# The down projection in plain float32 on two column tiles

## The edit

Each unit of `w_down` is multiplied straight from `raw`, in plain float32, and GpSimd's product goes in plain float32 into `fdn`. There is no high or low half of the down weights or of their activations. Of the two 128-row pieces of a unit, piece 0 is summed in output rows 0 to 63 and piece 1 in rows 64 to 127, which are added at the end as before. The last unit has the same order of quarters as the others.

```diff
-        both = t1h[:, 0:o1].rearrange("p (k r) -> p k r", k=KF)
+        fdn = flat_xs[:, 0:KF * OWN].rearrange("p (k r) -> p k r", k=KF)
...
             def product(i):
 
                 pool.wait_ge(f_silu, i + 1)
-                G.tensor_tensor(fs[:, i % 2, :, :], cv[:, i % 2, 0:2, :], cv[:, i % 2, 2:4, :],
+                G.tensor_tensor(fdn[:, 2 * i:2 * i + 2, :], cv[:, i % 2, 0:2, :], cv[:, i % 2, 2:4, :],
                                 ALU.mult).then_inc(f_prod, 1)
-                pool.wait_ge(f_prod, i + 1)
-                fhi = both[:, 2 * i:2 * i + 2, 0:OWN]
-                st.link(G.tensor_copy(fhi, fs[:, i % 2, :, :]))
-                G.tensor_tensor(both[:, 2 * i:2 * i + 2, OWN:2 * OWN], fs[:, i % 2, :, :], fhi.bitcast(F32),
-                                ALU.subtract).then_inc(f_lo, 1)
...
             def hi_to(last):
 
-                while nxt[0] <= min(last, NU - 1):
+                while nxt[0] <= min(last, U_DOWN - 1):
...
             def lo_to(last):
 
-                while nxt[0] <= min(last, NU - 1):
+                while nxt[0] <= min(last, U_DOWN - 1):
...
             for d in range(KF // 2):
                 u = U_DOWN + d
                 last = d == KF // 2 - 1
-                wait_lo(pe, u)
                 if d == 0:
                     for c in range(2):
                         pe.wait_ge(wide_free[c], 1)
-                pe.wait_ge(f_lo, d + 1)
-                order = [(kk, c) for kk in range(2) for c in range(2)]
-                for kk, c in sorted(order, key=lambda at: at[1]) if last else order:
-                    if u >= HALVED and (kk, c) == ((0, 1) if last else (1, 0)):
-                        wait_lo(pe, u, 1)
-
-                    k, part, o = 2 * d + kk, 2 * c + kk if last else 2 * kk + c, wide[:, c, :]
-                    opens = d == 0 and kk == 0
-                    if not opens:
-                        MM(o[0:OWN, :], both[:, k, 0:OWN], weights(u, part, 0, W, unit), start=False, stop=False)
-                    ins = MM(o, both[:, k, :], weights(u, part, 0, W, high), start=opens, stop=last and kk == 1)
-                    if opens:
-                        MM(o[0:OWN, :], both[:, k, 0:OWN], weights(u, part, 0, W, unit), start=False, stop=False)
-
-                        MM(o[0:OWN, :], ident[0:ROWS, HALO:ROWS], hh[:, c * W:(c + 1) * W], start=False, stop=False)
-                    if last and kk == 1:
+                if u < HALVED:
+                    pe.wait_ge(loaded[u % LOADS], 16 * (u // LOADS + 1))
+                pe.wait_ge(f_prod, d + 1)
+                for c in range(2):
+                    if u >= HALVED:
+                        if c == 0:
+                            pe.wait_ge(half_in[u - HALVED], 16)
+                        else:
+                            pe.wait_ge(loaded[u % LOADS], 16 * (u // LOADS + 1))
+                    for kk in range(2):
+                        ins = MM(wide[kk * OWN:(kk + 1) * OWN, c, :], fdn[:, 2 * d + kk, :],
+                                 weights(u, 2 * c + kk, 0, W, loaded_unit), start=d == 0, stop=last)
+                    if d == 0:
+                        ins = MM(wide[0:OWN, c, :], ident[0:ROWS, HALO:ROWS], hh[:, c * W:(c + 1) * W], start=False,
+                                 stop=False)
+                    if last:
                         ins.then_inc(down_done, 1)
```

More of the change, by code:

```diff
@@ L70 @@
 QUARTERS = slice(0, W), slice(W, 2 * W)
-LAST = NU - 1
 HALVED = NU - 2
@@ L92 @@
 J = {name: n for n, name in enumerate(JOBS)}
-def parts_split(u, half=0):
-    return u + 1 + half + max(0, u - HALVED)
 class Steps:
@@ L227, in build_program @@
         kr = lambda t, o, n: t[:, o:o + n * ROWS].rearrange("p (k r) -> p k r", k=n)
-        o1 = KF * 2 * OWN
-        both = t1h[:, 0:o1].rearrange("p (k r) -> p k r", k=KF)
-        mh, ml = kr(t1h, o1, KD), kr(t1l, o1, KD)
-        o2 = o1 + KD * ROWS
+        fdn = flat_xs[:, 0:KF * OWN].rearrange("p (k r) -> p k r", k=KF)
+        mh, ml = kr(t1h, 0, KD), kr(t1l, 0, KD)
+        o2 = KD * ROWS
         nh, nl = kr(t1h, o2, KD), kr(t1l, o2, KD)
@@ L240, in build_program @@
         cv = seg[:, 0:8 * OWN].rearrange("p (b f n) -> p b f n", b=2, f=4)
-        fs = seg[:, 8 * OWN:12 * OWN].rearrange("p (b f n) -> p b f n", b=2, f=2)
         taps_up = seg[:, 12 * OWN:20 * OWN].rearrange("p (b f n) -> p b f n", b=2, f=4)
@@ L288, in build_program @@
         h_sq, hn_hi, hn_lo, r2_ready = sem("h_sq"), sem("hn_hi"), sem("hn_lo"), sem("r2_ready")
-        f_conv, f_silu, f_prod, f_lo = sem("f_conv"), sem("f_silu"), sem("f_prod"), sem("f_lo")
+        f_conv, f_silu, f_prod = sem("f_conv"), sem("f_silu"), sem("f_prod")
         both_ready, vb_low, vb_sum = sem("both_ready"), sem("vb_low"), sem("vb_sum")
@@ L294, in build_program, with wait_lo @@
         dve_steps, pool_steps = sem("dve_steps"), sem("pool_steps")
-        def wait_lo(eng, u, half=0):
-            eng.wait_ge(lo_ready, parts_split(u, half))
+        def wait_lo(eng, u):
+            eng.wait_ge(lo_ready, u + 1)
         def wait_bank(eng, job):
@@ L485, in hi_to @@
                         act.wait_ge(units_done, u - HIGHS + 1)
-                    if u >= HALVED:
-                        act.wait_ge(half_in[u - HALVED], 16)
-                        A(high(u)[:, FIRST], loaded_unit(u)[:, FIRST], ACT.Copy).then_inc(hi_ready, 1)
                     act.wait_ge(loaded[u % LOADS], 16 * (u // LOADS + 1))
-                    part = SECOND if u == 0 or u >= HALVED else slice(0, 4 * W)
+                    part = slice(0, 4 * W) if u else SECOND
                     A(high(u)[:, part], loaded_unit(u)[:, part], ACT.Copy).then_inc(hi_ready, 1)
@@ L765, in lo_to @@
             def lo_to(last):
-                while nxt[0] <= min(last, NU - 1):
+                while nxt[0] <= min(last, U_DOWN - 1):
                     u = nxt[0]
[L769 to L773, removed]
+                    part = slice(0, 4 * W) if u else SECOND
+                    dve.wait_ge(hi_ready, u + 1)
+                    V.tensor_tensor(unit(u)[:, part], loaded_unit(u)[:, part], high(u)[:, part].bitcast(F32),
+                                    ALU.subtract).then_inc(lo_ready, 1)
                     nxt[0] += 1
@@ L1558, in lay_units @@
     for d in range(KF // 2):
-        order = (1, 2, 0, 3) if U_DOWN + d == LAST else (1, 0, 2, 3)
-        units[U_DOWN + d] = w_down[2 * d * P:(2 * d + 2) * P].reshape(2, P, 2, W).transpose(order).reshape(P, 4, W)
+        units[U_DOWN + d] = w_down[2 * d * P:(2 * d + 2) * P].reshape(2, P, 2, W).transpose(1, 2, 0, 3).reshape(P, 4, W)
     return units.reshape(NU, P, 4 * W)
```

## What the kernel has to compute

```python
n = rms_norm(h, norm2_w[l])
up = causal_dwconv(n @ w_up[l], conv_f_w[l], conv_f_b[l])
a_up, v_up = jnp.split(up, 2, axis=-1)
h = h + (jax.nn.silu(a_up) * v_up) @ w_down[l]
...
return rms_norm(h, final_norm_w)
```

## Baseline

| | before |
|---|---|
| time, median of 3 runs | 425.08 us |
| profiled execution, time / span | 424.55 / 422.8 us |
| TensorE (PE) busy | 385.9 us, 91% |
| VectorE (DVE) busy | 332.2 us, 79% |
| ScalarE (ACT) busy | 250.9 us, 59% |
| GpSimd (POOL) busy | 123.1 us, 29% |
| read from HBM | 93.61 MB, 222 GB/s over the span |

### Profiler output for the unedited kernel

How to read it: one execution, slowest core, us unless ns; L and a number is a source line. 1 busy time by engine, 2 the same in 40 slices (tenths; PEclk the granted TensorE clock), 3 DMA queues, 4 the chain that set the end, 5 groups by cost and what they waited for, 6 DMA issues and landing times.

```text
span 422.8 us, 4705 instructions; the slowest of 8 cores (418.1 to 422.8 us)
## 1 busy us (share of the span) xinstructions
PE 385.9 (91%) x1760; PEld 259.1 (61%) x1760; DVE 332.2 (79%) x363; ACT 250.9 (59%) x263; POOL 123.1 (29%) x107
## 2 busy tenths in 40 slices
PE   3979999989999999999998799999899898989792
PEld 3757688768778768857654455555555455554461
DVE  1688999974594485488369988398988999999994
ACT  2864369875472283083767568355776766757753
POOL 2210002932407005304213060400002456474730
PEclk9888999999999999999999999999999999999998
DMA  7999432522252061255469999899999989898801
GB/s 104 335 332 346 192 121 99 198 101 99 95 204 95 19 236 62 88 200 198 172 164 297 328 343 333 290 326 317 326 346 325 311 301 320 288 337 301 296 37 25
DMA packets 15575, 94.17 MB, mean 223 GB/s; under 512 B 2089, under 2 KB 2345, under 8 KB 5057
## 3 DMA queue, kind: packets, MB, share of 16 engines
q1 hardware_dynamic: 14733, 91.88, 64.3%
q10 hardware_dynamic: 820, 2.00, 1.9%
HBM read 93.61 MB, written 0.26 MB: 222 GB/s over the span
## 4 chain that ended last, share of the span: by engine, by line
PE 45%; DVE 38%; issue 9%; ACT 3%; DMA 3%; POOL 2%; SPq 1%; ACTq 0%; POOLq 0%; DVEq 0%
DVE wlo L772 19%; PE wide L1189 17%; PE narrow L1207 15%; DVE xs L855 4%; PE wide L1414 3%; DMA raw<-units 3%; PE aux L1347 2%; DVE seg L1116 2%; PE aux L1333 2%; ACT whi L491 1%; DVE xs L785 1%; DVE seg L1127 1%; DVE seg L1122 1%; DVE t1l L827 1%; DVE seg L1125 1%
## 5 line engine op out<-in xcount | busy, mean ns | idle before, releaser
L772 DVE TENSOR_TENSOR wlo<-raw,whi 128x2048 fp32r<-128x2048 f32 (+1 forms) x87 | 195.2, 2273 | 29.3 <-ACT whi L491 29.2
L491 ACT ACTIVATE whi<-raw 128x2048 fp32r<-128x2048 f32 (+1 forms) x85 | 157.7, 1876 | 16.7 <-PE narrow L1207 10.3
L1207 PE MATMUL narrow<-whi,t1h 128*66 128x512 f32 (+1 forms) x192 | 77.6, 404 | 11.1 <-DVE wlo L772 11.1
L1207 PE MATMUL narrow<-wlo,t1h 128*66 128x512 f32 (+1 forms) x192 | 75.5, 393 | 0.0
L1207 PE MATMUL narrow<-whi,t1l 128*66 128x512 f32 (+1 forms) x192 | 75.3, 392 | 0.0
L1189 PE MATMUL wide<-t1h,whi 128*128 128x512 f32 x160 | 67.2, 420 | 6.1 <-DVE t1l L799 3.8
L1189 PE MATMUL wide<-t1h,wlo 128*128 128x512 f32 x160 | 63.8, 399 | 0.0
L1189 PE MATMUL wide<-t1l,whi 128*128 128x512 f32 x160 | 63.8, 399 | 0.0
L1207 PEld LDWEIGHTS narrow<-whi,t1h 128*66 128x66 f32 (+1 forms) x192 | 26.2, 137 | 31.7 <-DVE wlo L772 10.9
L855 DVE SCALAR_TENSOR_TENSOR xs<-wide,par,xs 128x511 f32<-128x511 f32 (+2 forms) x48 | 31.9, 738 | 10.7 <-ACT xs L500 10.7
L1189 PEld LDWEIGHTS wide<-t1h,whi 128*128 128x128 f32 x160 | 31.0, 194 | 13.9 <-issue 5.1
(11 more groups left out here) (245 smaller groups left out, 556.8 us busy)
## 6 DMA issues: line engine op xcount, KB each, us to landing
raw<-units SPq DMA_DIRECT2D x82, 1024.0 KB, 7.2
raw<-units SPq DMA_DIRECT2D x5, 512.0 KB, 8.5
btok<-x_cols SPq DMA_DIRECT2D x4, 256.0 KB, 8.0
seg<-x_cols SPq DMA_DIRECT2D x4, 256.0 KB, 7.8
btok<-ln ACTq DMA_DIRECT2D x2, 512.0 KB, 11.2
raw<-units SPq DMA_DIRECT2D x2, 256.0 KB, 6.7
xs<-spatial ACTq DMA_DIRECT2D x1, 264.0 KB, 6.7
out<-va SPq DMA_DIRECT2D x1, 256.0 KB, 3.0
```

Of the source, the lines that this page charges most:

```text
L491: A(high(u)[:, part], loaded_unit(u)[:, part], ACT.Copy).then_inc(hi_ready, 1)
L772: V.tensor_tensor(unit(u)[:, part], loaded_unit(u)[:, part], high(u)[:, part].bitcast(F32), ALU.subtract).then_inc(lo_ready, 1)
L1207: ins = MM(o, a(kk), weights(u, kk, 0, W, w), start=first and biased is None and kk == 0 and i == 0, stop=last and kk == 3 and i == 2)
```

## On the chip

Faster: a run takes 1.5% less time than it did.

| | before | after |
|---|---|---|
| time, median of 4 runs | 424.81 us | 418.74 us |
| ratio of the times | | 0.985, 95% interval 0.9818 to 0.9883 |
| profiled execution, time / span | 424.55 / 422.8 us | 419.46 / 417.7 us |
| spans of the 8 cores | 418.1 to 422.8 us | 410.0 to 417.7 us |
| TensorE busy | 385.9 us | 382.7 us |

The kernel is 6.1 us faster (424.81 - 418.74). The interval of the ratio is 5.0 to 7.7 us of 424.81.

A forecast was written before the change was run, and what follows sets the result against it. VectorE was taken to pace the kernel's end, leaving TensorE alone after the change. Products ending 5.6 us sooner, plus up to 1 us in the up stage, took 425.1 to 418.5 to 419.5; predicted 419 us, range 415 to 432.

The forecast's parts named there:

- The pace: Kernel's end, down products: VectorE sets the pace at 2.42 us per low half; after the change the path is TensorE alone.
- The price of a plain product: Down stage on TensorE: a plain float32 product of 512 columns is two passes of about 0.43 us, 0.86 us in all.
- the prediction's losing case: Down stage: tiles run one after the other, products end near 427.5, kernel takes 437 us; slower was given 0.20.
- The two tiles at once: Down stage: products kk=0 and kk=1 overlap on two column tiles, about 1.8 us a unit; chance three in four.
- The size of the stage: Down stage: 20 us for units, 1.7 residual products, about 0.9 last up transposes; products end near 409.5, 5.6 us sooner.
- The step that missed: Up stage: GpSimd's load falls, so VectorE's subtraction may drop a little from 2.42 us, up to 1 us more gain.
- The sum: Whole kernel: 5.6 us from the down stage and up to 1 us from the up stage, from 425.1 to 418.5 to 419.5.

## Afterwards

### Why the prediction was right

The cause, stated outright: the down stage before was paced by VectorE, which for each unit of weights subtracted a rounded copy to get the low half, in about 2.4 us, and was busy for 27.27 of 28.4 us. The change takes that work away, and TensorE, no longer waiting, runs the stage in 21.4 us instead of 28.2. With the splits of the down weights put back and waited for, and all else as in the changed kernel, it took 427.19 us, 1.0027 of the time before (0.9996 to 1.0058). With the low halves alone left out of the kernel before (and their part missing from its result), it was 0.9887 (0.9826 to 0.9947). The plain float32 products are cheap enough for this only because two column tiles work side by side: on one tile the kernel took 438.07 us.

- **The pace.** The prediction said that VectorE sets it and that TensorE is left as the only path. That held: VectorE has 2.43 us of work in the stage after, and TensorE is busy for 21.47 of 21.6 us.
- **The price of a plain product.** Its two passes were put at 0.43 us each, from a recorded length of 0.62 us and the overlap of 0.17 us seen in single-pass products. That working gives 0.45, not 0.43. With all products on one column tile, passes started 0.43 us apart, and the kernel took 438.07 us, 12.0 us more than before; the prediction's losing case, the tiles one after the other, had been put at 437, also 12 us more. That the number written down was right to the hundredth is luck; the mechanism is not.
- **The two tiles at once.** This was the open step, given three chances in four. They overlap fully: each step of 0.43 us holds two passes, and ten units took 17.4 us (392.7 to 410.1), 1.74 each, where 1.8 was assumed. The Trainium skill, "TensorEngine Tiling (Array Packing)", states in Key Properties that different tiles can load weights and multiply in parallel. The trace agrees: 88 passes in 20.8 us with two tiles, and in 39.6 us with one.
- **The size of the stage.** The prediction added up 22.6 us (20 for the units, 1.7 for the products that add the residual `h`, 0.9 for the last transposes); the stage took 21.4. The eleven units were sized 1.1 us too long (11 x 1.72 = 18.9), the transposes 0.5 too long (0.4 instead of 0.9). The residual cost slightly more than 1.7: all its four passes are on the tile of rows 0 to 63, so that tile had eight passes in the first unit, which took 3.6 us (388.7 to 392.3), 1.9 over a plain unit. So the stage became 6.8 us shorter (28.2 - 21.4), not 5.6; from first to last start it is 7.0 or more on every core.
- **The step that missed.** A gain of up to 1 us had been added for VectorE's subtractions in the up stage, since GpSimd does less beside them. They didn't become faster: 2418 ns before, 2415 after, with GpSimd's work between 345 and 385 us down from 22.85 us (core 3, before) to 7.58 us (core 5, after). The mean hides nothing: they alternate between 2.55 and 2.28 us in both kernels. The up stage still has VectorE as its pace, as the chain of waits after shows (start us, length us, what):

```profile
357.48 1.01 issue
358.49 2.55 DVE wlo L755
361.04 0.72 DVE seg L1099 x3
361.76 0.20 issue
361.96 0.41 DVE seg L1105
...
365.28 2.54 DVE wlo L755
```

  One pair of up units takes 6.79 us from low half to low half (365.28 - 358.49), as before (356.78 - 349.98 = 6.80 on the chain of the kernel before).
- **The sum.** The two mis-sized terms, a gain put 1.2 us too small for the down stage and up to 1 us too large for the up stage, roughly cancel, so part of the closeness (419 predicted, 418.7 measured) is luck. The measured gain of 6.1 us in the slowest core is less than the 6.8 us of the stage, but its interval (5.0 to 7.7 us) holds both. In the profiled executions the slowest core began the down stage at 386.9 us before and at 388.7 after. That is spread between cores and not a cost of the change: over the eight cores the mean start is 384.8 before and 384.9 after, and the mean span fell from 420.7 to 413.9 us, the 6.8 us of the stage.

### What to carry to other kernels

Find out which engine paces a stage before weighing the cost of its products: here most of the gain (5.2 of 7.0 us of the stage) came from taking a 2.4 us job a unit off VectorE, which set it. Then check that the new form doesn't slow the engine that is left. A plain float32 product occupies TensorE for 0.86 us on one tile; here the outputs have 64 rows, and two independent sums in two column tiles hide one product beside another, while on one tile the same simplification is a loss of 12 us. Judge the overlap of tiles by the starts of passes or loads, not by their recorded lengths (592 ns for a pass with and without another beside it), and don't count on a neighbour's lighter work to speed up the pacing engine unless a trace shows it.

### What the runs showed of the hardware

- Plain float32 passes of 512 columns start 0.43 us apart on one column tile of 64, and two such passes, one on each tile, share a step of 0.43 us. The tile with more passes sets the time: in the first unit the residual's four passes all went to the tile of rows 0 to 63, and eight steps were needed for twelve passes (388.7 to 392.3 us).
- The order in which the program gives the two tiles hardly matters within a unit: alternating after each product gave a ratio of 0.985 to before, four passes of one tile and then four of the other 0.9862, both with 1.72 us a unit. In strict order of start, with each pass waiting for its own tile, only the last pass of one tile could run beside the first of the other, and the second form would take 2.58 us a unit (6 steps of 0.43). In its trace two passes start together at 392.32 us, right after the last transposes, though three others stand between them in the program. The Trainium skill, "TensorE: Matmul & The Clock Gate", says in Part 3 that matmuls start and end in strict program order, with no reordering. The measured pace differs from what that rule gives here, and the measurement decides: passes on different column tiles are not held to it.
- VectorE's subtraction of 128 x 2048 float32 takes as long in the up stage (2.42 us on average) with GpSimd at a third of its former load beside it. In the down stage there was a small difference: a subtraction with GpSimd at work beside it took 2371 ns before (start 393.2, core 3), and one at the same place in the kernel with the splits put back, GpSimd idle, 2278 ns (393.7, core 6). No run isolates the reason.
- GpSimd's instructions, on the other hand, are recorded longer beside VectorE: in the kernel after, its product of 128 x 128 float32 took 2.09 us next to a subtraction (start 383.95, core 5) and 0.45 us while VectorE was idle (389.77). So a long busy time of GpSimd doesn't say that it holds VectorE up.
- TensorE's granted clock fell from 1.00 to 0.50 (1.2 GHz) at 400 to 402 us on core 3 before, after 0.05 us of work in the two microseconds ahead. Core 0 kept 1.00 and took the same 28.2 us for the stage.
